# The weight ring of a two-block transformer kernel: three slots of its own instead of five

### What does this kernel compute?

```python
def first_block(x, ...):
    for i in range(DEPTH):                       # DEPTH = 2
        h = rwkv7_time_mix(x, ...) if i % 2 == 0 else moba_attention(x, ...)
        x = layer_norm(ALPHA * x + h, ln_mix_g[i], ln_mix_b[i])
        x = layer_norm(ALPHA * x + swiglu_ffn(x, ffn_w_in[i], ffn_w_down[i]), ln_ffn_g[i], ln_ffn_b[i])
    return x

def second_block(x, mem, ...):
    n = _rmsnorm(h, norm_mix_g[l]); z = n @ w_in[l]
    ...
    h = h + (g_conv * y_conv + g_attn * y_attn) @ w_mix_out[l]
    h = h + _cross_attention(_rmsnorm(h, norm_x_g[l]), _rmsnorm(mem, norm_mem_g[l]), wx_q[l], wx_kv[l], wx_o[l])
    hf = _rmsnorm(h, norm_ffn_g[l]) @ w_ff1[l]
    h = h + jnp.square(jax.nn.relu(hf)) @ w_ff2[l]
    return _rmsnorm(h, norm_final_g)
```

### What was edited?

`RG` has three slots instead of five. The early pieces keep five: their slots 3 and 4 now lie in the last 4096 columns of `PA`, which grows by 32 columns. Every piece behind `EARLY` takes slot index modulo 3. The program is built with the default size of the dynamic DMA scratch area instead of 256 bytes; no transfer of the kernel is issued by GpSimd.

```diff
-NPA = NLOW + 18048
+NPA = NLOW + 18080
...
 for _i, _n in enumerate(RING):
-    _k = _i % 5
+    _k = _i % 5 if _n in EARLY else _i % 3
     SLOT[_n], BEFORE[_n] = _k, _held.get(_k)
...
-        RG = ctx.enter_context(nc.sbuf_tensor("RG", [128, 5, 2048], F32))
+        RG = ctx.enter_context(nc.sbuf_tensor("RG", [128, 3, 2048], F32))
...
         def ring(name):
-            return RG[:, SLOT[name], :]
+            n = SLOT[name]
+            return RG[:, n, :] if n < 3 else PA[:, NPA - (n - 2) * 2048:NPA - (n - 3) * 2048]
...
-    nc = _bacc.Bacc("TRN2", target_bir_lowering=False, num_devices=1, dynamic_dma_scratch_size=256)
+    nc = _bacc.Bacc("TRN2", target_bir_lowering=False, num_devices=1)
```

### What does the profiler show before the change?

One profiled execution on the slowest core, in us unless ns is written; L12 is line 12 of the kernel. 1 busy time (PEld: TensorE's weight loads), 2 busy tenths in 40 slices (PEclk: granted clock), 3 DMA queues, 4 the chain that ended last, 5 costly groups with the idle time before them and its releaser, 6 DMA issues.

```text
span 1511.8 us, 21626 instructions
## 1 busy us (share of the span) xinstructions
PE 1404.2 (93%) x9280; PEld 1257.6 (83%) x9280; DVE 881.8 (58%) x1277; ACT 634.3 (42%) x899; POOL 78.5 (5%) x44
## 2 busy tenths in 40 slices
PE   7989899997899998999899999899988888799997
PEld 3676898996899997866699999798978887699996
DVE  5168525427654447555554455698998755465554
ACT  1342342433534434444444343543444545554443
POOL 0010120001200002100200000100000000000000
PEclk9999999998999999999999999998999999999999
DMA  9423000005555553632166555554543534255650
GB/s 286 144 74 111 1 1 1 1 10 186 183 183 192 182 189 120 207 111 85 48 231 195 176 187 167 168 155 140 168 140 112 168 112 133 90 195 170 197 177 28
DMA packets 154384, 204.97 MB, mean 136 GB/s; under 512 B 7441, under 2 KB 128401, under 8 KB 154161
## 3 DMA queue, kind: packets, MB, share of 16 engines
q1 hardware_dynamic: 154288, 203.59, 41.2%
HBM read 202.53 MB, written 1.05 MB: 135 GB/s over the span
## 4 chain that ended last, share of the span: by engine, by line
PE 73%; DVE 20%; ACT 5%; issue 1%; DMA 0%; DVEq 0%; SPq 0%; ACTq 0%
PE PS L467 18%; PE PS L468 17%; PE PS L469 17%; DVE PH L1962 6%; DVE WL L1540 4%; PE PS L755 3%; PE PS L742 3%; PE PS L759 2%; PE PS L658 2%; DVE AL L1567 2%; PE PS L603 1%; PE PS L708 1%; DVE PA L1774 1%; PE PS L623 1%; ACT Xb L1100 1%
## 5 line engine op out<-in xcount | busy, mean ns | idle before, releaser
L1540 DVE TENSOR_TENSOR WL<-RG,WH 128x2048 fp32r<-128x2048 f32 x163 | 372.3, 2291 | 222.3 <-ACT WH L1081 222.3
L467 PE MATMUL PS<-AH,WH 128*128 128x256 f32 x1664 | 480.0, 288 | 16.1 <-DVE AL L1567 12.3
L468 PE MATMUL PS<-AL,WH 128*128 128x256 f32 x1664 | 474.9, 285 | 0.0
L469 PE MATMUL PS<-AH,WL 128*128 128x256 f32 x1664 | 474.5, 285 | 0.0
L1081 ACT ACTIVATE WH<-RG 128x2048 fp32r<-128x2048 f32 x164 | 311.3, 1906 | 90.4 <-PE PS L469 86.4
L467 PEld LDWEIGHTS PS<-AH,WH 128*128 128x128 f32 x1664 | 323.4, 194 | 23.9 <-issue 11.4
L468 PEld LDWEIGHTS PS<-AL,WH 128*128 128x128 f32 x1664 | 323.6, 194 | 1.7 <-issue 0.2
L469 PEld LDWEIGHTS PS<-AH,WL 128*128 128x128 f32 x1664 | 323.4, 194 | 0.0
L467 PE MATMUL PS<-WH,HH 128*128 128x512 f32 x304 | 118.7, 390 | 0.0
L468 PE MATMUL PS<-WL,HH 128*128 128x512 f32 x304 | 118.7, 390 | 0.0
L469 PE MATMUL PS<-WH,HL 128*128 128x512 f32 x304 | 118.3, 389 | 0.0
(11 more groups left out here) (268 smaller groups left out, 1786.3 us busy)
## 6 DMA issues: line engine op xcount, KB each, us to landing
RG<-in_ffn_w_in SPq DMA_DIRECT2D x44, 1024.0 KB, 5.1
RG<-in_w_ff SPq DMA_DIRECT2D x32, 1024.0 KB, 5.4
RG<-in_w_in SPq DMA_DIRECT2D x30, 1024.0 KB, 5.2
RG<-in_ffn_w_down SPq DMA_DIRECT2D x22, 1024.0 KB, 4.9
RG<-in_w_rkv SPq DMA_DIRECT2D x12, 1024.0 KB, 5.4
RG<-in_moba_w_qkv SPq DMA_DIRECT2D x12, 1024.0 KB, 5.7
RG<-in_w_o SPq DMA_DIRECT2D x4, 1024.0 KB, 9.2
RG<-in_wx_kv SPq DMA_DIRECT2D x4, 1024.0 KB, 5.8
```

Source lines behind the costliest of these rows:

```text
L467: e.matmul(o, lh, rh, start=start, stop=False)
L468: e.matmul(o, lh, rl, start=False, stop=False)
L469: return e.matmul(o, ll, rh, start=False, stop=stop)
L1540: v.tensor_tensor(WL[:, lo_n % NW, :], ring(SPLIT[lo_n]), WH[:, lo_n % NW, :].bitcast(F32), ALU.subtract).then_inc(s_lo, 1)
```

### How fast was the old version?

| | |
|---|---|
| time | 1516.34 us, median of 3 runs (1513.93 to 1517.4) |
| the profiled execution | 1513.93 us, span 1511.8 us, granted TensorE clock 0.972 |
| busy | TensorE matmul 93%, weight load 83%, VectorE 58%, ScalarE 42%, GpSimd 5% |
| chain that ended last | PE 73%, DVE 20%, ACT 5%, issue 1%, DMA 0% |

### Did it help?

New time over old: 1.0081, so slower.

The kernel with three slots takes 1527.01 us (median of 4 runs, 1525.79 to 1529.86), the kernel before 1515.13 us (4 runs, 1513.12 to 1517.4): a ratio of 1.0081, 95% interval 1.0059 to 1.0102, some 12 us slower. The two profiled executions lie further apart: that of the changed kernel is a long one, 1531.04 us with a span of 1528.9 us, and that of the kernel before a short one, 1513.93 us with 1511.8 us.

A forecast was written before the change was run, and what follows sets the result against it. TensorE, busy 93% of the span, was taken as the bound, with the loss ahead of the layer norms; 6 + 3 + 3 + 1 us gave 13, so 1516.3 + 13 = 1529 us, between 1520 and 1539.

The forecast's parts named there:

- Long runs of pieces lose nothing: Away from the norms: three slots turn a piece every 3.1 us, one is needed every 4.5 us; no loss, no gain.
- Attention's norm: Attention's output norm: next split ends at 744.6, sums begin 7.2 us later, the fourth starts about 748.6; 6 us lost.
- First norm: First layer norm: fourth sum at about 380.4 instead of 379.11, plus 1.5 us for two other ring fills; 3 us lost.
- Two norms behind feed-forwards: Norms after the feed-forwards: 579.7 against 578.35, so 1.4 us lost each, 3 us together.
- Pieces that wait for memory weights and gains: Ring pieces whose slots memory weights and gains must free first: estimated 1 us lost.

### Why was the prediction right, and which of its terms were off?

The main cause is as forecast: with three slots the 1 MB weight piece that is split ahead of a layer norm's sums is issued only when the piece three ring places before it has been split, and ScalarE and VectorE, which run their programs in order, hold the sums until it has landed and been split. At the attention's norm VectorE stands idle for 7.04 us between two splits that ran back to back before. The four norms lose 12.0 us of the profiled execution, 10.8 of them by this and 1.2 by a lower clock of TensorE ahead of the first. With one extra slot used by those four pieces alone the kernel took 1516.71 us beside 1516.98 us of the kernel before (ratio 1.0008, interval 0.9995 to 1.002); with five slots and those four pieces issued late it took 1523.91 us (1.0057, 1.0041 to 1.0073).

- *Long runs of pieces lose nothing.* The forecast was that three slots keep up away from the norms. Right: with the extra slot for the four pieces nearly all the others stayed on a ring of three, and the time was that of the kernel before.
- *Attention's norm.* Forecast as 6 us, measured 5.0. The sums begin 7.1 us later (forecast 7.2), with the forecast's three terms: 5.04 us of landing, 1.93 of ScalarE's copy and 2.2 of VectorE's remainder. Two terms behind that were off, and they cancel in part. The fourth sum starts 5.0 us behind the first, where the forecast had 4.0. And 1.9 us come back that the forecast did not have: before, the norm's last step waited 2.11 us for ScalarE, which first copied the product of the memory weights' matmuls; after, these matmuls run ahead of the fourth sum, and the wait is 0.27 us. VectorE before and after:

```profile
746.59 0.16 DVE L1613 RECIPROCAL ST<-ST 128x1 f32<-128x1 f32 x1 [2.11 <-ACT ST L1135]
```

```profile
760.60 0.16 DVE L1614 RECIPROCAL ST<-ST 128x1 f32<-128x1 f32 x1 [0.27 <-ACT ST L1136]
```

- *First norm.* Forecast as 3 us, measured 4.1. Of these 1.2 us are the lower clock ahead of the split before it (0.50 of the full clock granted in 5 us, where the kernel before had 0.62), which the run with five slots and late pieces shows too. The 2.9 us that remain are near the forecast, from other parts: the piece took 7.57 us to land, behind two other pieces, where the forecast had 5.1 and 1.5, the fourth sum starts 5.0 us behind the first instead of 4.0, and the wait of the norm's last step for ScalarE shrank here as well, from 2.12 to 0.27 us.
- *Two norms behind feed-forwards.* Forecast as 1.4 us each, measured 1.6 and 1.3. At the first of them the sums began 2.5 us later, as the piece took 6.20 us to land, and 0.9 us came back in the same way.
- *Pieces that wait for memory weights and gains.* Forecast as 1 us without a row, and no run shows it. The profiled execution loses 0.9 and 1.4 us, together 2.3, where these waits lie. But the same kernel with its scratch area put back to 256 bytes, whose waits there are nearly the same (6.9 and 7.8 us, beside 8.1 and 7.7), gains 1.3 us in the first of these places and loses 4.6 in the other, and the run with the extra slot for the four pieces loses 0.0 and 0.1. With own slots for the memory weights and gains the time stayed at 1526.58 us (1.0072, 1.005 to 1.0093).
- *Other terms.* The forecast had none for the clock. Beside the 1.2 us at the first norm the profiled execution has 1.0 us ahead of it (from 155 to 160 us, where TensorE was granted 0.50 of the full clock, 0.76 in the kernel before), 1.9 us back in the second feed-forward and 3.7 us behind the fourth norm, of which 2.9 us go with a lower clock and 0.8 us are without an explanation. So 12.0 + 2.3 + 1.0 - 1.9 + 3.7 = 17.1 us. The timed runs moved by 11.9 us in the medians, near the forecast's 13. The norms' part was forecast as 12 us and is 10.8; that the whole came out so near is in part luck, as it contains shifts that the forecast did not have.

The scratch area, which the diff also changes, is not the loss: with it put back to 256 bytes alone the kernel took 1529.7 us (1.0094, 1.0077 to 1.0112). The Trainium skill, page "DMA: Bandwidth & Descriptors", section "SWDGE vs HWDGE vs iDMA", has the rings in that area as those of transfers that GpSimd issues, and says that transfers issued from SyncE do not pass through them. All transfers of this kernel are issued by SyncE, and the run agrees.

The Trainium skill, page "DMA: Bandwidth & Descriptors", section "Anatomy of one DMA — SWDGE (gpsimd) path", fits a transfer on GpSimd's path by 2.0 us and 436 GB/s; for 1 MB that is an estimate of 4.4 us. The traces here, on SyncE's path, have 5.04 us for a piece issued into an idle queue, and 7.57 us for one issued behind two others.

### What carries over to other kernels?

Count a ring's depth at the joints, not in the steady run: list for each piece which piece frees its slot and when, and look for consumers that, in program order, take a piece early and do something urgent next. A gap of this kind can be closed with one slot for the few pieces at the joints, or by moving their split behind the urgent work (not tried here). Idle time that an engine spends waiting for a transfer is no measure of loss: with the extra slot for the four pieces ScalarE still waited 31.9 us for weight transfers and lost nothing that could be measured, while with own slots for the memory weights and gains it waited 22.0 us and the median was 9.6 us above that of the kernel before.

### What did the runs show of the hardware that was not expected?

In these profiles the stretches of TensorE's lower clock fall at other places when a gap moves, and that shifts the time by some microseconds without any work having changed. Behind the attention's norm (windows of TensorE, counted from the start of the fourth sum, 742.63 before and 758.49 after: us, busy time (matmuls), granted clock, DMA share, GB/s), the kernel before:

```profile
752.63:757.63 5.00, 2.43 (x17) 1.00 0.65 210
757.63:762.63 5.00, 3.38 (x16) 0.55 0.60 188
762.63:767.63 5.00, 5.00 (x35) 0.77 1.07 356
```

and the changed kernel:

```profile
758.49:763.49 5.00, 2.73 (x16) 0.83 0.01 3
763.49:768.49 5.00, 5.00 (x24) 0.83 0.00 0
768.49:773.49 5.00, 2.05 (x15) 1.00 0.64 210
773.49:778.49 5.00, 4.80 (x39) 1.00 0.97 301
778.49:783.49 5.00, 5.00 (x44) 1.00 0.93 328
```

Before, TensorE was half idle for 5 us behind the norm, and then ran the first feed-forward pieces partly at the lower level (0.55 and 0.77 are mixes of 1.2 and 2.4 GHz; 35 matmuls in 5 us, 44 at the full clock). After, it had been idle longer inside the norm; the lower level fell there, in transposes and memory matmuls, and the feed-forward began at 1.00. That goes with the 1.9 us that came back; the two runs that lost 5.3 and 5.2 us at that norm (five slots with four pieces issued late, and own slots for memory weights and gains) got 2.3 us back, too, and the run with the extra slot for the four pieces, whose gaps are those of before, got nothing back. The changed kernel with its scratch area at 256 bytes lost 4.9 us at that norm and got only 0.6 back: there the lower level reached into the feed-forward again (0.60 granted, 27 matmuls in the 5 us from 774.49).

It goes the other way in the cross-attention, in windows of 10 us. The kernel before, and then the changed kernel:

```profile
1270.00:1280.00 10.00, 8.25 (x51) 0.83 0.01 2
1300.00:1310.00 10.00, 8.05 (x36) 1.00 0.09 14
```

```profile
1285.00:1295.00 10.00, 8.30 (x45) 0.71 0.01 2
1315.00:1325.00 10.00, 7.77 (x27) 0.83 0.04 8
```

In the cross-attention the profiled execution lost 2.9 of the 3.7 us behind the fourth norm (the first of the squares ahead of it starts 14.2 us later than before, the last behind it 17.1), and no split waits for a transfer there. That the clock is the cause of these 2.9 us is read from these rows and was not put to a test of its own; the changed kernel with its scratch area at 256 bytes lost nothing there. A gap need not move for such a shift: the 0.9 and 1.3 us that the run with five slots and late pieces had lost before its first late piece fell in a part that runs as in the kernel before. Differences of 1 to 4 us between the stages of two single profiles are therefore, by themselves, no measure of a change.
